# Routed experts: the down products' high-weight passes at double width, with the halves added on VectorE

## The chip, the cores and the metric

The kernel runs on one NeuronCore of a Trainium2 chip. The metric is the device time of one execution in microseconds; the median of several runs is compared.

## The reference

A decoder layer over 2048 tokens of width 1024: an input projection, three token mixers side by side, an output projection, and then an expert network. Only the last part is touched here. Each token goes to 4 of 32 experts:

```python
hid = ragged_dot(xs, w_up, group_sizes) + b_up[e_sorted]          # (rows, 1024) x (1024, 2048)
x_glu = minimum(hid[:, 0::2], 7.0)
x_lin = clip(hid[:, 1::2], -7.0, 7.0)
act = x_glu * sigmoid(1.702 * x_glu) * (x_lin + 1.0)
out = ragged_dot(act, w_down, group_sizes) + b_down[e_sorted]     # (rows, 1024) x (1024, 1024)
y = zeros.at[tok].add(out * gate)
```

All of it is float32.

## The kernel before

The products are made to float32 accuracy in three passes of a faster type: each operand is split into a high and a low part, and high x high, low x high and high x low are summed in PSUM. Stages follow one another with a barrier between them: norm, input projection, mixers, branch projections, the end of mixing with the routing, and `run_experts`, which is about half of the time (from 2340 us to the end at 4757 us).

`run_experts` works through *blocks*. A block is up to 320 gathered token rows of one expert. Its columns (the tokens, which are the moving side) are rounded up to a class of `WIDTHS`: 224, 232, ..., 304, 320. `each_block` runs the blocks sorted by class, narrow ones first, with one loop for each class, so that the width is a constant of the code. `joined(width)` is true where two widths fit a PSUM bank of 512 columns, that is up to 256.

In a block there are 12 *chunks* n of 256 weight columns: 8 up chunks (`UP` is 8) and 4 down chunks (n = 8 to 11, called UP to UP+3 here). A chunk has 4 *units* m; a unit is 2 of the 8 k-tiles, with 2 halves a of 128 output columns each. So a chunk has 16 groups (k, a), each of which accumulates into `acc[2 * (n % 2) + a]`. Four banks are in use, and a bank comes round every second chunk.

- **TensorE.** `unit` (L2678) issues the matmuls. In a joined up chunk a group is two matmuls: the high weights against the high and low activations side by side, to a result twice as wide, and the low weights against the high activations, into its first half. Elsewhere a group is three matmuls of one width. `free_bank` (L2669) waits until the bank's last contents were read; for the down chunks' banks that is the semaphore `y_taken`. `turn_y` (L2660) transposes finished rows of y back, half of the columns at a time; for the first half it runs in chunk n = `PAIRS - 2` (UP+2) after unit m = 1 and waits for four `y_taken` of the block, which are the two halves of chunks UP and UP+1. `turn_x` (L2651) transposes the next block's gathered rows. `x_ready` lets a block begin.
- **ScalarE.** `split` (L2426) makes a unit's high weights, four chunks ahead; since 16 units are held, it first waits until TensorE has used the unit whose place it takes. Thus the splits of a chunk's units follow TensorE through that chunk. `take_down` (L2459) evicts a down bank with its bias to `yT` once its sum is done, one between the splits of m = 0 and m = 1, the other between m = 1 and m = 2. `split_x` takes the next block's transposed rows from PSUM, after the split of m = 2. `gate` (L2469) scales the transposed y.
- **VectorE.** `split` (L2546) makes the low weights behind ScalarE's high ones, `split_x` the low part of the rows, also after m = 2. In a joined up chunk `open_glu` and `open_lin` add the two halves: one comes from ScalarE with the bias, the other is read from PSUM.
- **SyncE** loads 256 KB of weights a unit, 8 units ahead of VectorE's split. **GpSimd** gathers rows and scatters results.

Each engine runs its queue in the order of the code, with semaphores between the engines.

Of the kernel before, what the change touches and what calls it, by code (L numbers as in the profile page):

```python
# [22 lines left out]
F32R = mybir.dt.float32r  # L23
I32 = mybir.dt.int32
U32 = mybir.dt.uint32
ALU = mybir.AluOpType
ACT = mybir.ActivationFunctionType
AX = mybir.AxisListType.X

P = 128  # L30
# [1661 lines left out]
CAP = WIDTHS[-1]  # L1692
# [507 lines left out]
def run_experts(nc, io, ident, blocks):  # L2200
# [8 lines left out]
    CHUNKS = FF // P  # L2209
    BIAS_ROWS = E * CHUNKS // P  # L2210
    HALF = D // 2
    with ExitStack() as c:
        def sb(name, shape, dt=F32):
            return c.enter_context(nc.sbuf_tensor(f"e_{name}", shape, dt))
# [7 lines left out]
        xg = [sb(f"xg{i}", [P, D]) for i in range(BLOCK_TILES)]  # L2222
        x_both = sb("x_both", [P, KD, 2, CAP], F32R)
        x_hi, x_lo = x_both[:, :, 0, :], x_both[:, :, 1, :]
        a_hi, a_lo = sb("ahi", [P, CHUNKS, CAP], F32R), sb("alo", [P, CHUNKS, CAP], F32R)
        glu = [sb(f"glu{i}", [P, CAP]) for i in range(2)]
        sg = [sb(f"sg{i}", [P, CAP]) for i in range(2)]
        lin = [sb(f"lin{i}", [P, CAP]) for i in range(2)]
# [8 lines left out]
        def sig(name, per=1, ahead=0):  # L2237
            return Signal(io["sems"], nc, f"e_{name}", per, ahead)
# [5 lines left out]
        up_kept, down_kept, yT_cleared, rec_cleared = sig("up_kept"), sig("down_kept"), sig("yT_cleared"), sig("rec_cleared")  # L2244

        extra_made = sig("extra_made", 2 * UP)
        x_in, x_turned, x_hi_made, x_lo_made = sig("x_in"), sig("x_turned"), sig("x_hi_made"), sig("x_lo_made", 1, 1)
        x_ready = sig("x_ready")
        summed, taken, y_taken = sig("summed", PAIRS), sig("taken", 4 * UP, 1), sig("y_taken", 2 * (PAIRS - UP), 1)
# [5 lines left out]
        def joined(width):  # L2255
            return 2 * width <= 512
# [168 lines left out]
        def _(act):  # L2425
# [33 lines left out]
            def take_down(b, n, a, width):  # L2459

                j = 2 * (n - UP) + a
                if a == 0:
                    act.wait_ge(summed.sem, summed.after(b, n + 1))
                else:
                    act.wait_ge(used.sem, used.after(b, (n + 1) * PARTS))
                act.activation(yT[j // 4][:, j % 4, 0:width], acc[2 * (n % 2) + a][:, 0:width], ACT.Identity,
                               bias=down_bias[:, j:j + 1]).then_inc(y_taken.sem, 1)

            def gate(block, half, i):  # L2469
                act.wait_ge(y_turned.sem, block.out(half, i) + 2)  # L2470
# [74 lines left out]
        def _(dve):  # L2545
# [5 lines left out]
            def split_x(block, i):  # L2551
                dve.wait_ge(x_hi_made.sem, block.prior + i + 1)
                cols = slice(i * P, i * P + tile_rows(i))
                dve.tensor_tensor(x_lo[:, :, cols], xT[:].rearrange("p (k n) -> p k n", k=KD)[:, :, 0:tile_rows(i)],
                                  x_hi[:, :, cols].bitcast(F32), ALU.subtract).then_inc(x_lo_made.sem, 1)
# [36 lines left out]
            def split_a(b, n, width):  # L2592
                dve.wait_ge(a_hi_made.sem, a_hi_made.after(b, n + 1))
                dve.tensor_tensor(a_lo[:, n, 0:width], av[n % 2][:, 0:width], a_hi[:, n, 0:width].bitcast(F32),
                                  ALU.subtract).then_inc(a_lo_made.sem, 1)

            lo_made.open(dve)
            x_lo_made.open(dve)
            taken.open(dve)
# [19 lines left out]
            for b, width in each_block(dve):  # L2619
                now, following = Block(dve, b + 1), Block(dve, b + 2)  # L2620
                e = now.get(EXPERT, E - 1)
                dve.wait_ge(taken.sem, taken.after(b, 0))
                dve.tensor_copy(up_bias[:], bias[:, ds(e, 1), 0:2 * CHUNKS].rearrange("p a c -> p (a c)")).then_inc(
                    up_kept.sem, 1)
                dve.wait_ge(up_kept.sem, b + 1)
                for n in range(UP):
                    open_glu(b, n, width)
                    split(*ahead(b, n, 0))
                    open_lin(b, n, width)
                    weigh_glu(b, n, width)  # L2630
                    split(*ahead(b, n, 1))
                    multiply(b, n, width)
                    split(*ahead(b, n, 2))
                    split_a(b, n, width)
                    split(*ahead(b, n, 3))
                with following.tile(0):
                    split_x(following, 0)
                for n in range(UP, PAIRS):
                    for m in range(PARTS):
                        split(*ahead(b, n, m))  # L2640
                        i = n - UP + (0 if joined(width) else 1)
                        if m == 2 and 1 <= i < BLOCK_TILES:
                            with following.tile(i):
                                split_x(following, i)
                    if n == UP + (2 if joined(width) else 1):
                        dve.wait_ge(x_lo_made.sem, following.prior + following.live + 1)
                        dve.sem_inc(x_ready.sem, 1)

        @blk.tensor
        def _(pe):  # L2650
# [24 lines left out]
                else:  # L2675
                    pe.wait_ge(y_taken.sem, y_taken.after(b, 2 * (n - UP - 2) + a + 1))

            def unit(b, n, m, hi, lo, width):  # L2678

                u = n * PARTS + m  # L2680
                pe.wait_ge(lo_made.sem, lo_made.after(b, u + 1))
                for kk in range(KU):
                    k = m * KU + kk
                    for a in range(2):
                        if k == 0:
                            free_bank(b, n, a, width)
                        out, cols = acc[2 * (n % 2) + a][:, 0:width], slice(a * P, (a + 1) * P)
                        whi, wlo = w_hi[:, u % HELD, kk, cols], w_lo[:, u % HELD, kk, cols]
                        if n < UP and joined(width):
                            wide, both = acc[2 * (n % 2) + a][:, 0:2 * width], x_both[:, k, :, 0:width]  # L2690
                            if k < KD - 1:
                                pe.matmul(wide, whi, both, start=k == 0, stop=False)  # L2692
                                mm = pe.matmul(out, wlo, hi[:, k, 0:width], start=False, stop=False)  # L2693
                            else:
                                pe.matmul(out, wlo, hi[:, k, 0:width], start=False, stop=False)  # L2695
                                mm = pe.matmul(wide, whi, both, start=False, stop=True)  # L2696
                        else:
                            pe.matmul(out, whi, hi[:, k, 0:width], start=k == 0, stop=False)  # L2698
                            pe.matmul(out, wlo, hi[:, k, 0:width], start=False, stop=False)  # L2699
                            mm = pe.matmul(out, whi, lo[:, k, 0:width], start=False, stop=k == KD - 1)  # L2700
                        if k == KD - 1 and a == 0:
                            mm.then_inc(summed.sem, 1)
                mm.then_inc(used.sem, 1)
# [14 lines left out]
            for b, width in each_block(pe):  # L2718
                pe.wait_ge(x_ready.sem, b + 1)
                for n in range(PAIRS):  # L2720
                    for m in range(PARTS):
                        if n == 0 and m == 1:
                            before = Block(pe, b, PRIOR)
                        if n == 0 and m == 2:
                            before.load(LIVE)
                        if n == 2 and m == 0:
                            now = Block(pe, b + 1, PRIOR)
                        if n == 3 and m == 0:
                            now.load(LIVE)
                        if n == 4 and m == 0:  # L2730
                            following = Block(pe, b + 2, PRIOR)
                        if n == 5 and m == 0:
                            following.load(LIVE)
                        if n == UP:
                            pe.wait_ge(a_lo_made.sem, a_lo_made.after(b, (m + 1) * KU))
                        if n < UP:
                            unit(b, n, m, x_hi, x_lo, width)
                        else:
                            unit(b, n, m, a_hi, a_lo, width)
                        if n == 0 and m == 3:  # L2740
                            turn_y(before, 1, 0, y_taken.after(b, 0))
                            turn_y(before, 1, 1, y_taken.after(b, 0))
                        if n == 1 and m == 2:
                            turn_y(before, 1, 2, y_taken.after(b, 0))
                        if n == PAIRS - 2 and m == 1:
                            turn_y(now, 0, 0, y_taken.after(b, 4))
                            turn_y(now, 0, 1, y_taken.after(b, 4))
                        if n == PAIRS - 1 and m == 1:
                            turn_y(now, 0, 2, y_taken.after(b, 4))
                        if n == UP - 1 and m == PARTS - 1:  # L2750
                            turn_x(following, 0)
                        if joined(width) and UP + 1 <= n < UP + BLOCK_TILES and m == 1:
                            turn_x(following, n - UP)
                        if not joined(width) and UP <= n < UP + BLOCK_TILES - 1 and m == PARTS - 1:
                            turn_x(following, n - UP + 1)
# [88 lines left out]
```

## Time and profile before

| | |
|---|---|
| median of 3 runs | 4756.22 us (4755.43 to 4757.15) |
| the profiled execution, device time | 4759.36 us |
| its span in the profile | 4757.7 us |
| mean granted TensorE clock | 0.98 |
| TensorE, VectorE, ScalarE busy | 4573.3, 2972.1, 2179.2 us |

Every row below comes from this one execution. PE is TensorE's matmuls, PEld its weight loads, DVE is VectorE, ACT is ScalarE. The granted clock is a share of full speed: 1.00 is 2.4 GHz and 0.50 is 1.2 GHz. In a timeline a row begins with its start and its duration in us; rows of one kind that follow one another are merged, as x2 or x8. Matmuls overlap, so the distance between two starts tells what one costs, and its duration does not. Names of tiles have the prefix `e_` in the profile.

### The profile page before, as it was taken

The numbers are of one execution on the slowest core, as the hardware profiler recorded it, in microseconds if no ns is written. First come the engines' busy times: TensorE is split into PE (matmuls) and PEld (weight loads), VectorE is DVE, ScalarE is ACT, GpSimd is POOL, SyncE is SP. The second block draws the span as 40 slices with busy tenths as digits, with TensorE's granted clock in tenths as the row PEclk, the third lists the DMA queues.
The fourth block names the chain that finished last, engine by engine and source line by source line (L and its number), as shares of the span: only waits on it lengthen the run. The fifth ranks groups of instructions, "written<-read, shape, count | busy, mean of one in ns | idle before, by whom it ended". The sixth has DMA issues, their size and how long they took to land. (4 is left out here: it accounts for less than half of the span.)

```text
span 4757.7 us, 95976 instructions
## 1 busy us (share of the span) xinstructions
PE 4573.3 (96%) x29200; PEld 4198.8 (88%) x29201; DVE 2972.1 (62%) x5647; ACT 2179.2 (46%) x4080; POOL 426.4 (9%) x432
## 2 busy tenths in 40 slices
PE   6999999999899899989699999999999999999998
PEld 5888888888577678878599999999999999999997
DVE  7555565555588644355577777777665656565654
ACT  5222222222377631222366766666555555555554
POOL 0000000000222100012200000001010101010100
PEclk7999999999899999999799999999999999999999
DMA  5333342332444443444477777677675757575654
GB/s 193 109 115 104 120 166 98 110 112 93 163 160 157 161 149 134 153 165 141 137 209 230 225 224 216 203 223 213 188 205 179 212 173 219 166 212 172 199 171 127
DMA packets 571826, 797.71 MB, mean 168 GB/s; under 512 B 51216, under 2 KB 516624, under 8 KB 564624
## 3 DMA queue, kind: packets, MB, share of 16 engines
q1 hardware_dynamic: 548032, 718.01, 46.0%
q0 software_dynamic: 23632, 77.67, 7.0%
q8 instruction: 86, 1.41, 0.1%
q14 instruction: 76, 0.62, 0.0%
HBM read 645.79 MB, written 149.75 MB: 167 GB/s over the span
## 5 line engine op out<-in xcount | busy, mean ns | idle before, releaser
L2548 DVE TENSOR_TENSOR e_wlo<-e_raw,e_whi 128x512 fp32r<-128x512 f32 x1552 | 1053.7, 687 | 508.2 <-ACT e_whi L2430 490.9
L2430 ACT CAST e_whi<-e_raw 128x512 fp32r<-128x512 f32 x1552 | 959.7, 647 | 185.9 <-DMA e_raw<-in_w_up 160.3
L631 PE MATMUL p_acc<-p_hi,a_hi 128*128 128x464 f32 x1792 | 670.6, 374 | 10.2 <-DVE p_lo L521 10.2
L633 PE MATMUL p_acc<-p_hi,a_lo 128*128 128x464 f32 x1792 | 669.7, 374 | 0.0
L632 PE MATMUL p_acc<-p_lo,a_hi 128*128 128x464 f32 x1792 | 667.1, 372 | 0.0
L2698 PE MATMUL e_acc<-e_x_both,e_whi 128*128 128x264 f32 (+6 forms) x2176 | 640.4, 294 | 1.8 <-DVE e_lin L2579 1.8
L2700 PE MATMUL e_acc<-e_x_both,e_whi 128*128 128x264 f32 (+6 forms) x2176 | 636.9, 293 | 0.0
L2699 PE MATMUL e_acc<-e_x_both,e_wlo 128*128 128x264 f32 (+6 forms) x2176 | 636.9, 293 | 0.0
L2698 PE MATMUL e_acc<-e_ahi,e_whi 128*128 128x264 f32 (+11 forms) x2048 | 595.3, 291 | 0.0
L2700 PE MATMUL e_acc<-e_alo,e_whi 128*128 128x264 f32 (+11 forms) x2048 | 584.5, 285 | 0.0
L2699 PE MATMUL e_acc<-e_ahi,e_wlo 128*128 128x264 f32 (+11 forms) x2048 | 584.3, 285 | 0.0
L2692 PE MATMUL e_acc<-e_x_both,e_whi 128*128 128x464 f32 (+4 forms) x1680 | 566.0, 385 | 4.6 <-DVEq L2616 2.6
L473 ACT CAST p_hi<-p_raw 128x928 fp32r<-128x928 f32 x192 | 176.8, 969 | 626.1 <-PE p_acc L633 626.1
L2693 PE MATMUL e_acc<-e_x_both,e_wlo 128*128 128x232 f32 (+4 forms) x1680 | 459.1, 273 | 0.0
L2698 PEld LDWEIGHTS e_acc<-e_x_both,e_whi 128*128 128x128 f32 x2176 | 409.8, 188 | 2.9 <-DVE e_lin L2579 2.8
L2699 PEld LDWEIGHTS e_acc<-e_x_both,e_wlo 128*128 128x128 f32 x2176 | 409.9, 188 | 0.0
L2700 PEld LDWEIGHTS e_acc<-e_x_both,e_whi 128*128 128x128 f32 x2176 | 409.7, 188 | 0.0
L2699 PEld LDWEIGHTS e_acc<-e_ahi,e_wlo 128*128 128x128 f32 x2048 | 387.9, 189 | 0.0
L2698 PEld LDWEIGHTS e_acc<-e_ahi,e_whi 128*128 128x128 f32 x2048 | 387.9, 189 | 0.0
L2700 PEld LDWEIGHTS e_acc<-e_alo,e_whi 128*128 128x128 f32 x2048 | 387.4, 189 | 0.0
L631 PEld LDWEIGHTS p_acc<-p_hi,a_hi 128*128 128x128 f32 x1792 | 337.2, 188 | 50.2 <-issue 10.6
L633 PEld LDWEIGHTS p_acc<-p_hi,a_lo 128*128 128x128 f32 x1792 | 337.1, 188 | 42.2
(349 smaller groups left out, 7724.6 us busy)
## 6 DMA issues: line engine op xcount, KB each, us to landing
e_raw<-in_w_up SPq DMA_DIRECT2D x1040, 256.0 KB, 3.2
e_raw<-in_w_down SPq DMA_DIRECT2D x512, 256.0 KB, 4.1
p_raw<-in_w_in SPq DMA_DIRECT2D x64, 928.0 KB, 4.8
z<-p_z SPq DMA_DIRECT2D x32, 928.0 KB, 4.0
z<-p_u SPq DMA_DIRECT2D x32, 928.0 KB, 3.9
b_gates<-z SPq DMA_DIRECT2D x16, 1536.0 KB, 7.0
oT<-x_oT SPq DMA_DIRECT2D x16, 1024.0 KB, 9.6
b_raw<-oT SPq DMA_DIRECT2D x16, 1024.0 KB, 9.4
```

The source lines that it names most:

```text
L473: act.copy(w_hi[slot(b, j)][:, ks, :], operand[j][:, ks, :]).then_inc(hi_made.sem, 1)
L631: pe.matmul(out, a_hi[:, j, at], hi[:, k, :], start=k == 0, stop=False)
L632: pe.matmul(out, a_hi[:, j, at], lo[:, k, :], start=False, stop=False)
L633: mm = pe.matmul(out, a_lo[:, j, at], hi[:, k, :], start=False, stop=k == HALF_K - 1)
L2430: act.copy(held(w_hi, u), loaded(u)).then_inc(hi_made.sem, 1)
L2548: dve.tensor_tensor(held(w_lo, u), loaded(u), held(w_hi, u).bitcast(F32), ALU.subtract).then_inc(lo_made.sem, 1)
L2692: pe.matmul(wide, whi, both, start=k == 0, stop=False)
L2693: mm = pe.matmul(out, wlo, hi[:, k, 0:width], start=False, stop=False)
L2698: pe.matmul(out, whi, hi[:, k, 0:width], start=k == 0, stop=False)
L2699: pe.matmul(out, wlo, hi[:, k, 0:width], start=False, stop=False)
L2700: mm = pe.matmul(out, whi, lo[:, k, 0:width], start=False, stop=k == KD - 1)
```

## The change

In joined blocks the down products take the form that the up products have: the high weights meet the high and low activations side by side (`a_both`) in one matmul of twice the width, which leaves high x high + low x high in the bank's first half and high x low in its second. ScalarE evicts the second half with the bias to `yT` and signals `y_opened`. VectorE's new `add_down` adds the first half to it and signals `y_taken` in ScalarE's place; the two additions of a chunk stand behind that chunk's four weight splits in VectorE's queue. Blocks of more than 256 columns are as before.

```diff
--- before.py
+++ after.py
@@ -2222,7 +2222,8 @@
         xg = [sb(f"xg{i}", [P, D]) for i in range(BLOCK_TILES)]
         x_both = sb("x_both", [P, KD, 2, CAP], F32R)
         x_hi, x_lo = x_both[:, :, 0, :], x_both[:, :, 1, :]
-        a_hi, a_lo = sb("ahi", [P, CHUNKS, CAP], F32R), sb("alo", [P, CHUNKS, CAP], F32R)
+        a_both = sb("a_both", [P, CHUNKS, 2, CAP], F32R)
+        a_hi, a_lo = a_both[:, :, 0, :], a_both[:, :, 1, :]
         glu = [sb(f"glu{i}", [P, CAP]) for i in range(2)]
         sg = [sb(f"sg{i}", [P, CAP]) for i in range(2)]
         lin = [sb(f"lin{i}", [P, CAP]) for i in range(2)]
@@ -2244,6 +2245,7 @@
         up_kept, down_kept, yT_cleared, rec_cleared = sig("up_kept"), sig("down_kept"), sig("yT_cleared"), sig("rec_cleared")
 
         extra_made = sig("extra_made", 2 * UP)
+        y_opened = sig("y_opened", CHUNKS)
         x_in, x_turned, x_hi_made, x_lo_made = sig("x_in"), sig("x_turned"), sig("x_hi_made"), sig("x_lo_made", 1, 1)
         x_ready = sig("x_ready")
         summed, taken, y_taken = sig("summed", PAIRS), sig("taken", 4 * UP, 1), sig("y_taken", 2 * (PAIRS - UP), 1)
@@ -2463,8 +2465,11 @@
                     act.wait_ge(summed.sem, summed.after(b, n + 1))
                 else:
                     act.wait_ge(used.sem, used.after(b, (n + 1) * PARTS))
-                act.activation(yT[j // 4][:, j % 4, 0:width], acc[2 * (n % 2) + a][:, 0:width], ACT.Identity,
-                               bias=down_bias[:, j:j + 1]).then_inc(y_taken.sem, 1)
+                out, sums, own = yT[j // 4][:, j % 4, 0:width], acc[2 * (n % 2) + a], down_bias[:, j:j + 1]
+                if joined(width):
+                    act.activation(out, sums[:, width:2 * width], ACT.Identity, bias=own).then_inc(y_opened.sem, 1)
+                else:
+                    act.activation(out, sums[:, 0:width], ACT.Identity, bias=own).then_inc(y_taken.sem, 1)
 
             def gate(block, half, i):
                 act.wait_ge(y_turned.sem, block.out(half, i) + 2)
@@ -2594,6 +2599,13 @@
                 dve.tensor_tensor(a_lo[:, n, 0:width], av[n % 2][:, 0:width], a_hi[:, n, 0:width].bitcast(F32),
                                   ALU.subtract).then_inc(a_lo_made.sem, 1)
 
+            def add_down(b, n, a, width):
+
+                j = 2 * (n - UP) + a
+                out = yT[j // 4][:, j % 4, 0:width]
+                dve.wait_ge(y_opened.sem, y_opened.after(b, j + 1))
+                dve.tensor_tensor(out, out, acc[2 * (n % 2) + a][:, 0:width], ALU.add).then_inc(y_taken.sem, 1)
+
             lo_made.open(dve)
             x_lo_made.open(dve)
             taken.open(dve)
@@ -2642,6 +2654,9 @@
                         if m == 2 and 1 <= i < BLOCK_TILES:
                             with following.tile(i):
                                 split_x(following, i)
+                    if joined(width):
+                        add_down(b, n, 0, width)
+                        add_down(b, n, 1, width)
                     if n == UP + (2 if joined(width) else 1):
                         dve.wait_ge(x_lo_made.sem, following.prior + following.live + 1)
                         dve.sem_inc(x_ready.sem, 1)
@@ -2675,7 +2690,7 @@
                 else:
                     pe.wait_ge(y_taken.sem, y_taken.after(b, 2 * (n - UP - 2) + a + 1))
 
-            def unit(b, n, m, hi, lo, width):
+            def unit(b, n, m, hi, both, lo, width):
 
                 u = n * PARTS + m
                 pe.wait_ge(lo_made.sem, lo_made.after(b, u + 1))
@@ -2686,14 +2701,14 @@
                             free_bank(b, n, a, width)
                         out, cols = acc[2 * (n % 2) + a][:, 0:width], slice(a * P, (a + 1) * P)
                         whi, wlo = w_hi[:, u % HELD, kk, cols], w_lo[:, u % HELD, kk, cols]
-                        if n < UP and joined(width):
-                            wide, both = acc[2 * (n % 2) + a][:, 0:2 * width], x_both[:, k, :, 0:width]
+                        if joined(width):
+                            wide, moving = acc[2 * (n % 2) + a][:, 0:2 * width], both[:, k, :, 0:width]
                             if k < KD - 1:
-                                pe.matmul(wide, whi, both, start=k == 0, stop=False)
+                                pe.matmul(wide, whi, moving, start=k == 0, stop=False)
                                 mm = pe.matmul(out, wlo, hi[:, k, 0:width], start=False, stop=False)
                             else:
                                 pe.matmul(out, wlo, hi[:, k, 0:width], start=False, stop=False)
-                                mm = pe.matmul(wide, whi, both, start=False, stop=True)
+                                mm = pe.matmul(wide, whi, moving, start=False, stop=True)
                         else:
                             pe.matmul(out, whi, hi[:, k, 0:width], start=k == 0, stop=False)
                             pe.matmul(out, wlo, hi[:, k, 0:width], start=False, stop=False)
@@ -2734,9 +2749,9 @@
                         if n == UP:
                             pe.wait_ge(a_lo_made.sem, a_lo_made.after(b, (m + 1) * KU))
                         if n < UP:
-                            unit(b, n, m, x_hi, x_lo, width)
+                            unit(b, n, m, x_hi, x_both, x_lo, width)
                         else:
-                            unit(b, n, m, a_hi, a_lo, width)
+                            unit(b, n, m, a_hi, a_both, a_lo, width)
                         if n == 0 and m == 3:
                             turn_y(before, 1, 0, y_taken.after(b, 0))
                             turn_y(before, 1, 1, y_taken.after(b, 0))
```

## Rows read from the trace of the kernel before

**Rows 1.** The page, part 1: busy time of TensorE and its share.
```profile
PE 4573.3 (96%) x29200; PEld 4198.8 (88%) x29201; DVE 2972.1 (62%) x5647; ACT 2179.2 (46%) x4080; POOL 426.4 (9%) x432
```

**Rows 2.** The page, part 5: a line, count, busy us, mean ns, idle before.
```profile
L2692 PE MATMUL e_acc<-e_x_both,e_whi 128*128 128x464 f32 (+4 forms) x1680 | 566.0, 385 | 4.6 <-DVEq L2616 2.6
...
L2699 PEld LDWEIGHTS e_acc<-e_ahi,e_wlo 128*128 128x128 f32 x2048 | 387.9, 189 | 0.0
```

**Rows 3.** Windows: span, busy us of PE, PEld, DVE, ACT, POOL; clock, DMA, GB/s.
```profile
3000.00:3340.00 340.00, 340.00 (x2314) 313.50 (x2313) 249.62 (x522) 226.10 (x463) 31.92 (x31) 1.00 0.70 212
```

**Rows 4.** Timeline of TensorE, up chunks at 224, 240, 256 columns: start, duration.
```profile
2516.68 0.36 PE L2692 MATMUL e_acc<-e_x_both,e_whi 128*128 128x448 f32 x1
...
2520.82 0.38 PE L2692 MATMUL e_acc<-e_x_both,e_whi 128*128 128x448 f32 x1
...
2848.38 0.38 PE L2692 MATMUL e_acc<-e_x_both,e_whi 128*128 128x480 f32 x1
...
2852.66 0.38 PE L2692 MATMUL e_acc<-e_x_both,e_whi 128*128 128x480 f32 x1
...
3261.13 0.39 PE L2692 MATMUL e_acc<-e_x_both,e_whi 128*128 128x512 f32 x1
...
3265.68 0.39 PE L2692 MATMUL e_acc<-e_x_both,e_whi 128*128 128x512 f32 x1
```

**Rows 5.** Timeline of TensorE, down chunks at 224, 240 and 256 columns.
```profile
2534.24 0.27 PE L2698 MATMUL e_acc<-e_ahi,e_whi 128*128 128x224 f32 x1
...
2536.59 0.27 PE L2698 MATMUL e_acc<-e_ahi,e_whi 128*128 128x224 f32 x1
...
2536.92 1.03 PE L2666 MATMUL e_yp<-ident,e_yT 128*128 128x128 f32 x8
...
2863.90 0.28 PE L2698 MATMUL e_acc<-e_ahi,e_whi 128*128 128x240 f32 x1
...
2868.66 0.28 PE L2698 MATMUL e_acc<-e_ahi,e_whi 128*128 128x240 f32 x1
...
3277.48 0.28 PE L2698 MATMUL e_acc<-e_ahi,e_whi 128*128 128x256 f32 x1
...
3282.52 0.28 PE L2698 MATMUL e_acc<-e_ahi,e_whi 128*128 128x256 f32 x1
```

**Rows 6.** Timeline of ScalarE, from the end of the second down chunk.
```profile
2535.00 0.45 ACT L2466 ACTIVATE e_yT<-e_acc,e_down_bias 128x224 f32<-128x224 f32 x1
...
2535.89 1.02 ACT L2437 CAST e_x_both<-e_xT 128x1024 fp32r<-128x1024 f32 x1
...
2536.79 1.27 ACT L2430 CAST e_whi<-e_raw 128x512 fp32r<-128x512 f32 x2
```

**Rows 7.** Timeline of VectorE, the same stretch and the next chunk.
```profile
2536.94 1.23 DVE L2554 TENSOR_TENSOR e_x_both<-e_xT,e_x_both 128x1024 fp32r<-128x1024 f32 x1 [0.23 <-ACT e_x_both L2437]
...
2538.08 1.28 DVE L2548 TENSOR_TENSOR e_wlo<-e_raw,e_whi 128x512 fp32r<-128x512 f32 x2
...
2542.25 1.29 DVE L2548 TENSOR_TENSOR e_wlo<-e_raw,e_whi 128x512 fp32r<-128x512 f32 x2 [0.20 <-ACT e_whi L2430]
```

**Rows 8.** Groups by form, VectorE in the experts' stage: additions from PSUM.
```profile
L2562 DVE TENSOR_TENSOR e_glu<-e_glu,e_acc 128x232 f32<-128x232 f32 x32 | 12.5, 392 | 4.3 <-ACT e_glu L2452 4.3
...
L2562 DVE TENSOR_TENSOR e_glu<-e_glu,e_acc 128x256 f32<-128x256 f32 x16 | 6.7, 420 | 8.2 <-ACT e_glu L2452 8.1
```

**Rows 9.** Windows around two pauses of TensorE, columns as in group 3.
```profile
1204.20:1206.80 2.60, 0.03 (x1) 0.07 (x2) 0.64 (x1) 0.00 (x0) 0.00 (x0) 1.00 0.35 131
...
1208.00:1209.40 1.40, 1.38 (x7) 0.97 (x5) 0.70 (x4) 0.94 (x2) 0.00 (x0) 0.50 1.02 257
...
2355.80:2358.20 2.40, 0.63 (x3) 0.30 (x2) 1.59 (x5) 1.93 (x5) 0.00 (x0) 0.99 0.72 218
...
2358.20:2361.60 3.40, 3.20 (x11) 2.98 (x12) 3.25 (x9) 2.52 (x6) 2.08 (x2) 0.50 0.47 132
...
2361.60:2365.00 3.40, 3.40 (x23) 3.20 (x23) 3.33 (x9) 2.41 (x7) 0.24 (x2) 1.00 0.99 327
```

## Prediction

> **What bounds the kernel now.** I read the page first, then the windows of the experts' stage, then the timelines of TensorE, ScalarE and VectorE around one chunk of the down product, and last the windows in which TensorE's clock fell. On the page TensorE is busy for 96% of the span [rows 1]. In the experts' stage it is more than that: from 3000 to 3340 us it is busy for all 340 us at the full clock, VectorE for 250, ScalarE for 226, and DMA is at 0.70 [rows 3]. So in the blocks that the change touches TensorE sets the time, and whatever stops it is added in full, while VectorE has room on average. The page also gives the number of blocks: L2692 runs for 7 of 8 k, 2 banks and 8 chunks, 112 times a block, and is counted 1680 times [rows 2], which is 15 blocks of at most 256 columns. Durations of matmuls overlap (a 224-column one lasts 0.27 us, yet three begin within 0.336 us [rows 5]), so I price them by the distance of their starts and not by their durations.
>
> **What the change takes away: 64 matmuls a block.** A block has 4 down chunks, 8 k and 2 banks, so 64 groups. Each group of three matmuls becomes a double-width one and a single one. The streamed columns are the same, 3 x width. What a group costs in either form can be read off, because the up products of the same block already have the new form. At 224 columns thirteen groups of two lie between 2516.68 and 2520.82, 318 ns each [rows 4], and seven groups of three between 2534.24 and 2536.59, 336 ns each [rows 5]: 17 ns less. At 240 columns it is 329 against 340 ns, 11 less, and at 256 columns 350 against 360, 10 less (13 groups of two and 14 of three between the two rows shown of each) [rows 4, 5]. The mean of the three, 12.7 ns, over 15 x 64 = 960 groups saves **12.2 us**; the ends are 9.6 us (10 ns everywhere) and 16.3 us (17 ns).
>
> The Trainium skill (TensorE: Matmul & The Clock Gate, "Wait — 56ns, not 53.3ns?") speaks against the change: a matmul's time is its columns, and each adds some 2.5 ns when the clock is full. By it the 960 matmuls would save an estimated 2.4 us. The rows show 10 to 17 ns, and the measurement decides.
>
> **What it adds.** ScalarE's 8 evictions a block are as many and as wide as before, of the other half of the bank. VectorE gets 8 additions a block of a PSUM half to yT. The same form exists in the up phase, L2562: 392 ns at 232 columns, 420 at 256 [rows 8]. That is 3.2 us of VectorE per block of about 66 us, so by its busy share nothing. But y_taken, which frees the banks and releases the transposes of y, now comes from VectorE after these additions. They stand behind all four weight splits of their chunk and, in chunk UP+1, behind the split of the next block's second tile too. So the places where TensorE waits for y_taken must be gone through.
>
> **The place where it comes too late.** In chunk UP+2, after unit m=1, TensorE transposes the first half of y (L2666) once four y_taken have come, that is once both halves of chunk UP+1 are done. Take the 224-column block whose chunk UP+2 begins at 2534.24 [rows 5].
> - TensorE gets to the transposes at 2536.92, 2.68 us into the chunk [rows 5]. Today the last of the four evictions is ScalarE's at 2535.00, over at 2535.45 [rows 6]; TensorE doesn't wait.
> - With the change TensorE's eight groups take 8 x 0.318 = 2.54 us.
> - After the end of chunk UP+1 ScalarE does eviction, split, eviction, split, the next tile's x split (1.02 us at 2535.89), and then the splits that begin at 2536.79, of which the first is unit m=3 of UP+1 [rows 6]. None of it can start earlier: each split waits until TensorE has used the unit. VectorE follows: x split 1.23 us at 2536.94, then two weight splits at 2538.08, 1.28 us for both [rows 7]. The first of them is the last split of UP+1, and the additions come right behind it. The second starts 1.28 - 0.69 = 0.59 us after the first, so the additions begin at 2538.67 and last 0.7 (overlapped like the splits) to 0.8 us (end to end). A VectorE instruction starts 0.03 us after the ScalarE one that it waits for ends (2535.89 + 1.02 against 2536.94 [rows 6, 7]); I take the same for TensorE. y_taken is there at about 2539.45, 5.2 us into the chunk.
> - The stall is 5.2 - 2.54 = 2.65 us. At 256 columns TensorE arrives at 8 x 0.350 = 2.80 us and the two additions are some 0.06 us longer [rows 4, 8]: about 2.5. I take 2.58 on average, ends 2.4 and 2.8. Fifteen blocks: **38.7 us** (36 to 42).
>
> **The other waits for y_taken hold.** Bank 0 of UP+2 needs the additions of chunk UP. No x split lies between that chunk's splits, so they end a good 1 us before TensorE wants them. The additions of UP+2 come behind two splits that start at 2542.25 and end at 2543.54 [rows 7], so at 2544.3. They are wanted by x_ready and the next block's first bank, 24 groups and some 0.8 us of transposes after 2536.92, at 2545.8: 1.5 us to spare, 1.2 with shorter groups. The stall moves all three engines alike. The splits behind the additions on VectorE are four chunks ahead of their use, and the loads that SyncE issues behind them follow the same distance; both are covered.
>
> **What the stall does to the clock.** The trace has two pauses of that size. From 2355.8 to 2358.2 TensorE was busy for 0.63 of 2.40 us, and from 2358.2 to 2361.6 the granted clock was 0.50, the lower of the two levels (1.2 GHz), then 1.00 again. From 1204.2 to 1206.8 it was idle but for 0.03 us, and at 1208.0 the clock stood at 0.50 [rows 9]. So a stall of 2.5 us can cost more than itself: 3.4 us at half the clock lose at most 1.7 us. I take 1.5, since part of it can lie inside the stall. With both pauses followed by a fall, but only two to go by, I take four in five of the stalls: 12 x 1.5 = **18 us**; the ends are 0 and 15 x 1.7 = 25 us.
>
> On the same point the Trainium skill (TensorE: Matmul & The Clock Gate, "HAM oscillation — how this bites in real kernels") says that idle gaps between bursts of matmuls make the clock drop again, so that each burst starts slow, but it means longer gaps than this one. By it the 18 us would be zero and the time rival B's; the two pauses above disagree with it.
>
> **Sum.** -12.2 + 38.7 + 18 = +44.5 us. The profiled execution took 4759.36 us, so it would take 4803.9; it lay 3.1 us above the median of 4756.22. Against the median: **4800 us**, 0.9% slower. A difference under 0.2% (9.5 us) I count as no change.
>
> **The rivals.**
> - A, the forecast: a stall in each block, and a slow clock after most of them. 4800 us, its own range 4791 to 4808 (the clock term from 8 to 25 us). Chance 0.62.
> - B: the stalls come, the clock holds. -12.2 + 38.7 = +26.5, so 4783 us. For it: the two pauses lie at places where TensorE was broken up before or behind too; here it is dense on both sides. Chance 0.22.
> - C: a second wait takes hold, at x_ready or the next block's first bank, if VectorE comes more than the 1.2 us later that are to spare there. Each further microsecond costs 15 us: 4815 us and up. Against it: ScalarE and VectorE catch up during the stall. Chance 0.06.
> - D, faster: the removed weight loads were not hidden after all. A load lasts 189 ns [rows 2]; 960 of them are 181 us, and the time would be 4756 + 57 - 181 = 4632. The point from which it decides is 57 / 960 = 59 ns a group (40 ns if the clock holds). Against it: the up and down groups differ by 10 to 17 ns [rows 4, 5], and they differ by just this load. Chance 0.05.
> - E, no change: the additions are done by 3.4 us into the chunk, and the stall of 0.8 us is paid by the saving: 4756 us. That would take VectorE's queue without the x split of 1.23 us and one weight split in front of the additions; the order that I read leaves no way for it. Chance 0.05.
>
> **How the numbers follow.** Least of A and B: saving 16.3, stalls 36, clock 0, +20 us; most of A: 9.6, 42 and 25, +57 us. The range is 4777 to 4812 us and leaves out C, D and E. Slower 0.90, no change 0.05, faster 0.05.
>
> **What would show it.** In the changed profile, at L2666 in each of the 15 blocks, TensorE should wait some 2.5 us for VectorE's new addition, in all some 39 us. Down groups of two matmuls should start 318 to 350 ns apart. After most of the stalls the granted clock should read 0.50 for about 3.4 us, and TensorE's matmuls there be nearly twice as far apart. The blocks above 256 columns should take as long as before. The prediction is wrong if the additions end before the transposes are due (then I have misread VectorE's order), and its size is wrong first by the clock.

## The result and the profile after

The changed kernel takes 4799.9 us in the median of 4 runs (4796.56 to 4802.89), before 4756.68 us in the median of 4 (4755.43 to 4758.31). The ratio is 1.0088 (95% interval 1.0076 to 1.010): slower by 0.9%, and beyond the 0.2% that count as a change. The prediction was 4800 us.

Where the time comes in is seen from one small VectorE instruction, the copy of a block's bias with which each block begins. The timeline of VectorE shows it for the first block, for the sixteenth (the first of more than 256 columns), and for the last. Before:

```profile
2355.96 0.17 DVE L2623 COPY e_up_bias<-e_bias 128x16 f32 x1 [3.84 <-issue]
...
3372.10 0.17 DVE L2623 COPY e_up_bias<-e_bias 128x16 f32 x1 [3.96 <-issue]
...
4651.74 0.17 DVE L2623 COPY e_up_bias<-e_bias 128x16 f32 x1 [3.95 <-issue]
```

After:

```profile
2355.16 0.17 DVE L2635 COPY e_up_bias<-e_bias 128x16 f32 x1 [3.86 <-issue]
...
3411.31 0.17 DVE L2635 COPY e_up_bias<-e_bias 128x16 f32 x1 [3.29 <-issue]
...
4693.15 0.17 DVE L2635 COPY e_up_bias<-e_bias 128x16 f32 x1 [3.96 <-issue]
```

From the first to the sixteenth, over the 15 blocks of up to 256 columns, it is 1016.14 us before and 1056.15 after: 40.0 us more. From there to the last it is 1279.64 and 1281.84, 2.2 us more for blocks that the change leaves alone. The profiled executions differ by 41.1 us (4800.46 against 4759.36), so nearly all of the loss lies in the 15 blocks. This stretch, called the *stage* below, is the measure that all experiments are compared by, as it leaves out what the earlier stages add from run to run. It is read from one profiled execution of each kernel.

The waits of TensorE in the experts' part, after (who waited for whom: us in total, times, longest):

```profile
PE e_yp L2681 <- DVE e_yT L2607: 37.8, 15, 2.6
```

Fifteen waits, one a block, for the new addition, at the transposes of y. In the same 224-column class as [rows 5 to 7], the timeline of TensorE, from the start of chunk UP+2:

```profile
2538.47 0.36 PE L2707 MATMUL e_acc<-e_a_both,e_whi 128*128 128x448 f32 x1
...
2540.90 0.27 PE L2708 MATMUL e_acc<-e_a_both,e_wlo 128*128 128x224 f32 x1
...
2543.75 1.09 PE L2681 MATMUL e_yp<-ident,e_yT 128*128 128x128 f32 x8 [2.58 <-DVE e_yT L2607]
2544.59 0.46 PE L2707 MATMUL e_acc<-e_a_both,e_whi 128*128 128x448 f32 x1
...
2544.99 0.37 PE L2707 MATMUL e_acc<-e_a_both,e_whi 128*128 128x448 f32 x1
...
2546.26 0.38 PE L2707 MATMUL e_acc<-e_a_both,e_whi 128*128 128x448 f32 x1
```

and of VectorE:

```profile
2541.19 1.23 DVE L2559 TENSOR_TENSOR e_x_both<-e_xT,e_x_both 128x1024 fp32r<-128x1024 f32 x1 [0.22 <-ACT e_x_both L2439]
...
2542.33 0.68 DVE L2553 TENSOR_TENSOR e_wlo<-e_raw,e_whi 128x512 fp32r<-128x512 f32 x1
...
2542.93 0.68 DVE L2607 TENSOR_TENSOR e_yT<-e_yT,e_acc 128x224 f32<-128x224 f32 x2
```

The chunk begins at 2538.47; TensorE has issued its eight groups at 2541.0, 2.53 us in, and does nothing until 2543.75, 5.28 us in. On VectorE the next block's x split (2541.19), the split of m=3 (2542.33) and then both additions (2542.93, over at 2543.61) stand in the order in which the prediction has them. The last two rows of TensorE are four groups of two apart (2544.99 to 2546.26), 318 ns each; the groups of three took 336 [rows 5].

The granted clock around the stall of the first block and around that of the third, in windows (columns as in [rows 3]):

```profile
2403.20:2405.80 2.60, 0.02 (x2) 0.03 (x1) 2.58 (x5) 1.09 (x2) 0.00 (x0) 1.00 0.62 202
...
2406.30:2409.70 3.40, 3.40 (x15) 3.23 (x14) 0.00 (x0) 0.00 (x0) 0.00 (x0) 0.52 0.34 117
...
2409.80:2413.20 3.40, 3.40 (x23) 3.22 (x22) 1.24 (x2) 2.47 (x6) 0.00 (x0) 1.00 0.08 27
...
2540.90:2543.80 2.90, 0.32 (x3) 0.06 (x1) 2.68 (x6) 1.36 (x3) 0.00 (x0) 1.00 0.54 182
...
2543.80:2547.20 3.40, 3.40 (x24) 3.27 (x25) 0.41 (x1) 0.09 (x1) 0.00 (x0) 1.00 0.23 78
```

Both times TensorE pauses for some 2.6 us. After the first pause the clock is at the lower level for 3.4 us and TensorE gets through 15 matmuls where it otherwise does 23; after the other it stays at 1.00. In windows of 0.5 us over the stage, 7 of the 15 stalls are followed by such a stretch, each 3.4 us long.

### The profile page after: what moved, and what is told of

Its sections match the earlier page's. It is cut to its first block, busy times and chain, and to the rows that moved or that the text cites. A ratio compares the mean times of both kernels' runs of the same rounds, so it can differ in the third digit from the quotient of the medians.

```text
span 4798.7 us, 94176 instructions
## 1 busy us (share of the span) xinstructions
PE 4579.5 (95%) x28240; PEld 4173.5 (87%) x28241; DVE 3010.4 (63%) x5767; ACT 2179.0 (45%) x4080; POOL 427.6 (9%) x432
## 4 chain that ended last, share of the span: by engine, by line
PE 47%; DVE 1%; issue 1%; ACT 1%; DMA 1%; SPq 0%; DVEq 0%; ACTq 0%; POOLq 0%; POOL 0%
PE e_acc L2707 10%; PE e_acc L2713 9%; PE e_acc L2714 9%; PE e_acc L2715 9%; PE e_acc L2708 5%; PE e_yp L2681 2%; PE e_acc L2711 2%; PE e_xT L2672 1%; PE e_acc L2710 1%; DMA e_raw<-in_w_up 0%; DVE e_wlo L2553 0%; ACT e_x_both L2439 0%; ACT e_whi L2432 0%; DMA out<-e_ys,e_rec_out 0%; DVE e_x_both L2559 0%
## 5 line engine op out<-in xcount | busy, mean ns | idle before, releaser
L2713 PEld LDWEIGHTS e_acc<-e_x_both,e_whi 128*128 128x128 f32 x2176 | 409.5, 188 | 1.1 <-DVE e_lin L2584 0.6
L2714 PEld LDWEIGHTS e_acc<-e_x_both,e_wlo 128*128 128x128 f32 x2176 | 409.6, 188 | 0.0
L2715 PEld LDWEIGHTS e_acc<-e_x_both,e_whi 128*128 128x128 f32 x2176 | 409.5, 188 | 0.0
L632 PEld LDWEIGHTS p_acc<-p_lo,a_hi 128*128 128x128 f32 x1792 | 337.7, 188 | 40.6
L2707 PEld LDWEIGHTS e_acc<-e_x_both,e_whi 128*128 128x128 f32 x1680 | 316.9, 189 | 50.5 <-issue 3.0
L554 DVE TENSOR_TENSOR p_u<-p_acc,p_u 128x464 f32<-128x464 f32 x320 | 196.6, 637 | 254.7 <-PE p_acc L633 254.7
L2713 PE MATMUL e_acc<-e_a_both,e_whi 128*128 128x264 f32 (+6 forms) x1088 | 326.1, 300 | 0.0
L2708 PEld LDWEIGHTS e_acc<-e_x_both,e_wlo 128*128 128x128 f32 x1680 | 320.8, 191 | 2.9
L2715 PE MATMUL e_acc<-e_a_both,e_whi 128*128 128x264 f32 (+6 forms) x1088 | 319.1, 293 | 0.0
```

Source lines behind the costliest of these rows:

```text
L554: dve.tensor_tensor(out[:, q, :], acc[slot(b, j)][q][:, 0:G], other[:, q, :], ALU.add).then_inc(added.sem, 1)
L632: pe.matmul(out, a_hi[:, j, at], lo[:, k, :], start=False, stop=False)
L2707: pe.matmul(wide, whi, moving, start=k == 0, stop=False)
```

## The experiments

The theory: the change costs a wait at the transposes of y in each of 15 blocks and a slow clock after some of these waits, less the shorter groups. Against it stand that the additions cost by themselves wherever they are, that the double-width form saves nothing, or that the clock has no share. All ratios are to the kernel before and are given with their 95% interval. The stage, the waits and the falls are those of the one profiled execution of each run; a fall is a stretch at the lower of the two levels of the granted clock.

| run | ratio | stage against before, us | waits for the additions: times, longest us | clock falls at them |
|---|---|---|---|---|
| the change | 1.0088 (1.0076 to 1.010) | +40.0 | 15, 2.6 | 7 |
| e1_early_adds | 0.9975 (0.9966 to 0.9985) | -11.8 | none | 0 |
| e5_before_x | 0.9996 (0.9987 to 1.0005) | -0.7 | 15, 0.6 | 0 |
| e2_turn_later | 1.0024 (1.0014 to 1.0033) | +10.4 | 14, 1.3 | 0 |
| e6_x_last | 1.0060 (1.0045 to 1.0076) | +30.9 | 15, 2.0 | 6 |
| e4_filled_stall | 1.0073 (1.0058 to 1.0088) | +29.3 | filled | 0 |
| e3_three_matmuls | 1.0112 (1.0096 to 1.0127) | +49.0 | 15, 2.5 | 6 |

**e1_early_adds: the additions earlier in VectorE's queue.** The y_taken of a chunk no longer stands behind its last two splits and the x split.

```diff
                     for m in range(PARTS):
                         split(*ahead(b, n, m))
+                        if m == 1 and joined(width):
+                            add_down(b, n, 0, width)
+                            add_down(b, n, 1, width)
...
-                    if joined(width):
-                        add_down(b, n, 0, width)
-                        add_down(b, n, 1, width)
```

> The changed kernel with one edit: VectorE's two additions of a down chunk stand behind the split of unit m=1 instead of behind all four splits (and the next block's x split). Theory (the time is a stall at the transposes of y, plus the slow clock after some of the stalls, less the shorter matmul groups): the additions end some 2.3 us into the chunk, TensorE arrives at 2.54, so no stall and no slow clock are left, and only the saving of 11 us remains: about 4745 us, ratio to before 0.9976. Rival (the additions cost by themselves, as load on VectorE or as reads of PSUM beside TensorE's writes): their number is the same, so the time stays near that of the changed kernel, 1.006 to 1.009. A result in between would mean that a part of the loss lies elsewhere.

The median is 4747.92 us against 4758.6 us before, 10.7 us less, and the interval lies below 1. The timeline of TensorE at the same place:

```profile
2526.27 0.36 PE L2707 MATMUL e_acc<-e_a_both,e_whi 128*128 128x448 f32 x1
...
2528.81 1.04 PE L2681 MATMUL e_yp<-ident,e_yT 128*128 128x128 f32 x8
2529.60 0.45 PE L2707 MATMUL e_acc<-e_a_both,e_whi 128*128 128x448 f32 x1
```

and of VectorE:

```profile
2527.17 0.69 DVE L2553 TENSOR_TENSOR e_wlo<-e_raw,e_whi 128x512 fp32r<-128x512 f32 x1 [1.78 <-ACT e_whi L2432]
...
2527.78 0.68 DVE L2607 TENSOR_TENSOR e_yT<-e_yT,e_acc 128x224 f32<-128x224 f32 x2
...
2529.00 1.23 DVE L2559 TENSOR_TENSOR e_x_both<-e_xT,e_x_both 128x1024 fp32r<-128x1024 f32 x1
```

The additions begin at 2527.78 and are over at 2528.46, 2.2 us into the chunk that begins at 2526.27; the x split follows them. TensorE begins the transposes at 2528.81, 2.54 us in, without a wait. There are as many additions as in the change and they cost nothing that shows. What the shorter groups save is read without the first block, where the kernel before has a fall of the clock ahead of any down chunk [rows 9] which e1 lacks, as do the change and e4 (the other four runs have it). The copies of the second and the sixteenth block before (the latter is shown above, at 3372.10) and in e1:

```profile
2420.91 0.18 DVE L2623 COPY e_up_bias<-e_bias 128x16 f32 x1 [3.52 <-issue]
```

```profile
2414.52 0.17 DVE L2635 COPY e_up_bias<-e_bias 128x16 f32 x1 [3.22 <-issue]
...
3355.87 0.17 DVE L2635 COPY e_up_bias<-e_bias 128x16 f32 x1 [3.64 <-issue]
```

The 14 blocks between them take 951.19 us before and 941.35 in e1: 9.84 us less for 896 groups, 11.0 ns each. This is the version that beats both kernels, by 0.25% and 1.1%.

**e4_filled_stall: the wait without the pause.** The kernel does extra work here: 24 transposes of the identity, to a bank that the transposes of y overwrite.

```diff
-                    pe.wait_ge(y_taken.sem, evicted)
                     pe.wait_ge(y_gated.sem, block.out(half, i // 2) + 1)
+                    for j in range(filled):
+                        pe.transpose(yp[i % 2][:, 0:P], ident[:], ident[:])
+                    pe.wait_ge(y_taken.sem, evicted)
...
-                            turn_y(now, 0, 0, y_taken.after(b, 4))
+                            turn_y(now, 0, 0, y_taken.after(b, 4), 24 if joined(width) else 0)
```

Here `filled` is 24 for the first tile's first half in blocks of up to 256 columns, and 0 elsewhere.

> The changed kernel with extra work on TensorE: before it waits for the additions it transposes the identity 24 times into the bank that the transposes of y overwrite afterwards, in blocks of up to 256 columns. 24 x 0.1 us fill most of the stall of 2.6 us, so TensorE goes on as late as in the changed kernel, but without a pause. Theory (slow clock after 7 of the 15 stalls, 1.5 us each): the granted clock stays at 1.00 through these blocks and the time falls by some 10 us, to 4788 to 4792 us, ratio 1.0065 to 1.0077. Rival (the clock has no share): no change, 1.0088, or a little above where the filling lasts longer than the stall.

The timeline of TensorE, and below it the additions in that of VectorE:

```profile
2533.33 0.36 PE L2709 MATMUL e_acc<-e_a_both,e_whi 128*128 128x448 f32 x1
...
2535.88 2.78 PE L2680 MATMUL e_yp<-ident 128*128 128x128 f32 x24
...
2538.53 1.09 PE L2683 MATMUL e_yp<-ident,e_yT 128*128 128x128 f32 x8
```

```profile
2537.80 0.68 DVE L2607 TENSOR_TENSOR e_yT<-e_yT,e_acc 128x224 f32<-128x224 f32 x2
```

The extra transposes run from 2535.88 to 2538.53, and the additions are over at 2538.48: the filling ends with the stall. TensorE is 2.65 us late, 5.20 us into the chunk, and was not idle in between. The granted clock holds through these blocks (columns as in [rows 3]):

```profile
2360.00:3400.00 1040.00, 1038.47 (x6579) 951.94 (x6578) 792.62 (x1715) 688.29 (x1416) 86.49 (x87) 1.00 0.70 211
```

The stage is 10.7 us shorter than with the pause. The intervals of the two ratios overlap, so it is the single blocks that show what a fall costs. The copies that begin the second, third and fourth block, with the change and in e4:

```profile
2422.59 0.18 DVE L2635 COPY e_up_bias<-e_bias 128x16 f32 x1 [2.95 <-issue]
...
2491.42 0.17 DVE L2635 COPY e_up_bias<-e_bias 128x16 f32 x1 [2.89 <-issue]
...
2559.40 0.17 DVE L2635 COPY e_up_bias<-e_bias 128x16 f32 x1 [3.38 <-issue]
```

```profile
2418.91 0.17 DVE L2635 COPY e_up_bias<-e_bias 128x16 f32 x1 [2.92 <-issue]
...
2486.29 0.17 DVE L2635 COPY e_up_bias<-e_bias 128x16 f32 x1 [2.90 <-issue]
...
2554.17 0.17 DVE L2635 COPY e_up_bias<-e_bias 128x16 f32 x1 [3.37 <-issue]
```

The second block, with a fall in the change, takes 68.83 us there and 67.38 in e4; the third, without one, 67.98 and 67.88. So it is throughout: the seven blocks with a fall are 1.45 to 1.73 us longer than in e4, and seven of the eight without one 0.05 to 0.31 us, with the transposes a little sooner in e4 (5.20 us into the chunk and not 5.28). In the eighth of these e4 itself waits, for another tile:

```profile
2868.60 0.48 PE L2709 MATMUL e_acc<-e_a_both,e_whi 128*128 128x480 f32 x1 [1.24 <-DVE e_a_both L2599]
```

This wait and the sooner transposes nearly cancel in the sum, so the 10.7 us are close to what the seven falls cost, 1.5 us each. So the slow clock is a cost of its own: nearly the same delay without a pause goes without it. The rest, 29.3 + 11.8 = 41.1 us, or 2.74 us a block, is the delay itself.

**e2_turn_later: TensorE arrives later.** The additions stay where the change has them.

```diff
-                        if n == PAIRS - 2 and m == 1:
+                        if n == PAIRS - 2 and m == (2 if joined(width) else 1):
```

> The changed kernel with one edit: in blocks of up to 256 columns TensorE transposes the first half of y after unit m=2 of the last chunk but one, not after m=1; the additions stay where the change put them. Theory: TensorE arrives 3 x 4 x 0.32 = 3.8 us into the chunk, the additions are over at 5.28, so the wait is about 1.2 to 1.4 us instead of 2.6; 15 of them give 18 to 21 us, less 11 us of saving: +7 to +10 us without slow clock, at most +20 with it, 4764 to 4777 us, ratio 1.0015 to 1.0042. Rival (the loss does not come from this wait): unchanged, 1.008 to 1.010.

The waits of TensorE for the additions:

```profile
PE e_yp L2681 <- DVE e_yT L2607: 17.0, 14, 1.3
```

The waits are about half as long, no fall of the clock follows them, and the ratio lies where the theory had it and not where its rival did. In the fifteenth block TensorE waits for 1.05 us at the transposes of the next rows (L2672) instead.

**e5_before_x and e6_x_last: two more lengths of the wait.** e5 puts the additions behind the split of m=2, ahead of the x split. e6 leaves them behind all four splits and moves the x split on VectorE behind them.

```diff
 e5:
                         split(*ahead(b, n, m))
+                        if m == 2 and joined(width):
+                            add_down(b, n, 0, width)
+                            add_down(b, n, 1, width)
...
-                    if joined(width):
-                        add_down(b, n, 0, width)
-                        add_down(b, n, 1, width)
 e6:
-                        if m == 2 and 1 <= i < BLOCK_TILES:
+                        if m == PARTS - 1 and joined(width):
+                            add_down(b, n, 0, width)
+                            add_down(b, n, 1, width)
+                        if m == (PARTS - 1 if joined(width) else 2) and 1 <= i < BLOCK_TILES:
...
-                    if joined(width):
-                        add_down(b, n, 0, width)
-                        add_down(b, n, 1, width)
```

> The changed kernel with the two additions of a down chunk right behind the split of unit m=2, that is ahead of the next block's x split and of the split of m=3. Theory (each microsecond by which the additions miss TensorE is paid 15 times): the split of m=2 starts 1.80 us into the chunk and lasts 0.6 to the next start, the additions end 3.1 us in, TensorE arrives at 2.54: a wait of 0.5 to 0.6 us, 15 x 0.6 = 9 us against 12 us of saving, no slow clock: 4752 to 4756 us, ratio 0.999 to 1.000. Rival (any wait breaks TensorE's pipeline at about the same price): as with the wait of 1.3 us, 1.002 or more.

> The changed kernel with the x split of the next block moved behind the two additions on VectorE, so that the additions stand behind the four weight splits alone. Theory: VectorE still waits for ScalarE's split of m=3, which follows ScalarE's own x split and ends 3.2 us into the chunk; the additions end at about 4.5, the wait is 2.0 us, 15 x 2.1 = 31 us less 12: 4776 us without slow clock, 4787 with a slow clock after half of the waits, ratio 1.004 to 1.0065. Rival (the 1.23 us of the x split on VectorE was the whole delay, ScalarE has no part in it): the additions end at 4.1, 1.0025.

Their waits, first e5:

```profile
PE e_yp L2681 <- DVE e_yT L2607: 7.1, 15, 0.6
```

then e6:

```profile
PE e_yp L2681 <- DVE e_yT L2607: 29.0, 15, 2.0
```

Both came out as forecast. For e5 an unmeasurable ratio was the forecast: the waits just eat the saving, and no fall of the clock follows them. An interval that holds 1 does not tell it from the kernel before, but the 15 waits of 0.3 to 0.6 us are there. In e6 the wait in this class is 2.0 us, though 1.23 us of work were taken from in front of the additions. The timeline of VectorE in e6, and below it that of ScalarE, tell why:

```profile
2539.19 0.69 DVE L2553 TENSOR_TENSOR e_wlo<-e_raw,e_whi 128x512 fp32r<-128x512 f32 x1 [0.21 <-ACT e_whi L2432]
...
2540.65 0.69 DVE L2553 TENSOR_TENSOR e_wlo<-e_raw,e_whi 128x512 fp32r<-128x512 f32 x1 [0.77 <-ACT e_whi L2432]
...
2541.26 0.68 DVE L2607 TENSOR_TENSOR e_yT<-e_yT,e_acc 128x224 f32<-128x224 f32 x2
...
2541.85 1.22 DVE L2559 TENSOR_TENSOR e_x_both<-e_xT,e_x_both 128x1024 fp32r<-128x1024 f32 x1
```

```profile
2539.04 1.03 ACT L2439 CAST e_x_both<-e_xT 128x1024 fp32r<-128x1024 f32 x1
2539.94 1.22 ACT L2432 CAST e_whi<-e_raw 128x512 fp32r<-128x512 f32 x2
```

After the split of m=2 (2539.19) VectorE is idle for 0.77 us until ScalarE, which still does its own x split first (2539.04), has made the high weights (from 2539.94) for the split of m=3 (2540.65). So ScalarE's order holds the additions up too, and only half of the 1.23 us comes back.

**e3_three_matmuls: the additions and the stall without the shorter groups.**

```diff
+                        if n >= UP and joined(width):
+                            second = acc[2 * (n % 2) + a][:, width:2 * width]
+                            pe.matmul(out, whi, hi[:, k, 0:width], start=k == 0, stop=False)
+                            pe.matmul(out, wlo, hi[:, k, 0:width], start=False, stop=False)
+                            mm = pe.matmul(second, whi, lo[:, k, 0:width], start=False, stop=k == KD - 1)
-                        if joined(width):
+                        elif joined(width):
```

> The changed kernel, but each down group is three matmuls of single width again: high x high and low x high to the first half of the bank, high x low to the second half; evictions, additions and their order are those of the change. Theory: the saving of 11 to 12 us is lost, and the stalls are 0.14 us shorter each, since TensorE arrives 2.68 us into the chunk: +9 us on the changed kernel, about 4809 us, ratio 1.011 (1.009 to 1.013 as the clock falls more or less often). Rival (the double-width form saves nothing in the down chunks, or costs): the ratio stays at 1.008 or falls below it.

Its waits:

```profile
PE e_yp L2681 <- DVE e_yT L2607: 36.3, 15, 2.5
```

The stage is 9.0 us longer than with the change, with as many falls in all (six at the stalls and that of the first block) and stalls that are 1.5 us shorter together. That leaves some 10.5 us for the groups. The intervals of the two ratios overlap, so this rests on the stage, and it agrees with what e1 gave in another way. By this the double-width form does save in the down chunks, even though the chunk as a whole lost.

## Why the prediction was right

- **Where TensorE would wait.** One place was named, and all 15 waits are there; the other waits for y_taken, which were said to have 1 us and more to spare, do not show among TensorE's waits. That the order of VectorE's queue is the cause, and not the additions as work, is shown by e1: moved by two splits and an x split, they cost nothing that shows.
- **The length of the stall.** Forecast: additions ready 5.2 us into the chunk, TensorE there at 2.54. Measured: transposes at 5.28 and 2.53. The term was 38.7 us; e4 and e1 together give 41.1. The 0.16 us a block that were missing lie in the start of the transposes, which came 0.14 us after the additions ended (2543.61 to 2543.75), where I had taken 0.03 from two other engines, and in the step from the transposes to the next matmul, 0.84 us here (2543.75 to 2544.59) and 0.79 in e1 (2528.81 to 2529.60). The waits in the profile, 37.8 us, are less than the cost because they count from the end of the last matmul, which the transposes of e1 overlap.
- **The saving.** The term was 12.2 us, by 12.7 ns a group; e1 measures 11.0 ns over 14 blocks, which is 10.5 us for 960 groups. The Trainium skill (TensorE: Matmul & The Clock Gate, "Wait — 56ns, not 53.3ns?") has some 2.5 ns of fixed cost for a matmul at full clock; the measurement is four times that.
- **The clock.** This term was mis-sized: 18 us for falls after 12 of 15 stalls, where the profiled execution has 7, with 10.7 us in all (e4 against the change). 1.5 us for one fall was right: 10.7 / 7. I had two pauses in the trace of before to go by, and both had been followed by a fall. But the second of them is two shorter waits:

```profile
2357.19 0.47 PE L2692 MATMUL e_acc<-e_x_both,e_whi 128*128 128x448 f32 x1 [1.34 <-DVE e_glu L2562]
...
2358.40 0.74 PE L2692 MATMUL e_acc<-e_x_both,e_whi 128*128 128x448 f32 x1 [0.63 <-DVE e_lin L2575]
```

And the trace of before has one more pause like the stalls, which the prediction did not count: 2.56 us at 2060.10, in an earlier stage that the change leaves alone, with TensorE at work on both sides. The windows around it before the change, and then the pause and what follows it after the change:

```profile
2050.90:2060.10 9.20, 9.20 (x44) 7.34 (x42) 0.69 (x1) 0.00 (x0) 0.00 (x0) 1.00 0.58 239
2060.10:2062.70 2.60, 0.04 (x1) 0.07 (x1) 1.52 (x2) 1.01 (x1) 0.00 (x0) 1.00 0.00 0
...
2063.20:2066.60 3.40, 3.40 (x16) 2.80 (x15) 2.00 (x12) 0.98 (x2) 0.00 (x0) 1.00 0.38 154
```

```profile
2058.10:2060.70 2.60, 0.07 (x1) 0.01 (x1) 1.45 (x2) 1.01 (x1) 0.00 (x0) 1.00 0.00 0
...
2061.40:2064.80 3.40, 3.40 (x10) 2.62 (x9) 2.13 (x12) 0.85 (x2) 0.00 (x0) 0.50 0.38 154
```

Of the eight traces of this case four have a fall behind this pause (the change, e1, e2, e6) and four have none (before, e3, e4, e5). A pause of this size can be followed by a fall and need not be, with the same instructions, and a chance of four in five was too high for it. The Trainium skill (TensorE: Matmul & The Clock Gate, "HAM oscillation — how this bites in real kernels") means longer gaps than these. By that rule no stall should have slowed the clock, and the traces disagree: 7 of 15 stalls did, and 6 of 15 of those of up to 2.0 us in e6.

- **The sum.** -10.5 for the groups, -1.3 for the fall that the kernel before has in its first block and the changed one has not (what is left of the 11.8 us by which e1's stage is shorter), +41.1 and +10.7 are +40.0 us in the stage. That they add up proves nothing, as the terms are differences between the runs: e1 against before, e4 against e1, the change against e4. +44.5 was forecast and +43.2 measured between the medians. That 4800 and 4799.9 agree so closely is luck: the stall was 2.4 us larger, the saving 1.7 us smaller and the clock 7.3 us smaller than their terms, the fall in before's first block was no term at all, and some 3 us of the medians' difference are not in the stage of the profiled executions. The ends of the range are by its own terms 4776 and 4814 and not 4777 and 4812.
- **The rivals.** B (the clock holds) fails by the granted clock itself. C (a second wait) does not show. D (the weight load was on the path at 189 ns) fails by 11.0 ns. E (the additions in time, or nearly) is what e5 had to be built for.

Why 7 of the 15 stalls were followed by a fall, and why these, was not settled; 7 is the count of one execution.

## What to carry to other kernels

When a signal moves from one engine to another, its place in the new engine's queue decides, not the load: here VectorE was busy for about three quarters of the time and its 3 us of extra work a block were free, but the signal came 2.7 us late behind splits and behind ScalarE's order. So list what stands in front of the new signal, on its own engine and on those that feed it, and compare the moment it is given with the moment it is wanted. Where the work fits, move it to the front: two additions a chunk, moved by a few lines, turned a loss of 0.9% into a gain of 0.25%.

## What the runs showed of the hardware

- The cost of a pause of TensorE is not its length alone. With one wait a block, waits of up to 0.6 us (e5) and of 1.0 to 1.3 us (e2) were followed by no fall of the clock, those of 1.8 to 2.0 us (e6) in 6 of 15, those of 2.3 to 2.5 us (e3) in 6 of 15 and those of 2.4 to 2.6 us (the change) in 7 of 15 cases, each in one execution. Each fall lasted 3.4 us and cost 1.5 us.
- Useless work on TensorE in place of the pause kept the clock at 1.00, and the stage was 10.7 us shorter than with the pause (e4).
- A matmul less at the same number of streamed columns saved 11.0 ns in the mean over these widths (e1), by the rows of before from 10 ns at 256 columns to 17 at 224 [rows 4, 5].
